# Products of constants around the transposes of x at the end of a hybrid decoder step on eight cores

## The chip, the cores and the metric

The kernel runs as one program on all 8 cores of a Trainium2 chip. No core talks to another; each computes its own rows of the output. The metric is the device time of the slowest core in microseconds (us). The kernel before took 250.83 us in the median of three runs (250.62 to 251.38). A change of under 0.3% (0.75 us) can't be told from none.

Engines: TensorE (PE in the profile; PEld are its weight loads) multiplies matrices, VectorE (DVE) and ScalarE (ACT) work on the results, GpSimd (POOL) does a little arithmetic and starts some transfers, SyncE (SP) starts the others. TensorE's clock is granted by the chip: 1.00 in a row of the profile is 2.4 GHz, 0.50 is 1.2 GHz.

## The reference

One step of a one-layer decoder with two parallel mixers, a gated merge and a gated per-layer embedding. Cut to what matters for this change, its last lines are:

```
h = rmsnorm(x, g_pre)
... = split(h @ w_in)                      # queries, keys, values, gates of both mixers
u_a = (o_a * silu(za)) @ w_br_a ; u_b = (o_b * silu(zb)) @ w_br_b
merged = sigmoid(ga) * u_a + sigmoid(gb) * u_b
x = x + rmsnorm(merged @ w_out, g_post)
x = x + sigmoid(x @ w_ple_gate) * rmsnorm(p_i @ w_ple, g_ple)
```

There are 512 prompt rows and 8 sample rows of 1024 channels. Each core owns 64 prompt rows and one sample row, held twice (66 rows in all).

## The kernel before

All products with large weights are done in three parts to keep 32-bit accuracy: a weight tile of 128 x 1024 numbers arrives by DMA (w_raw), ScalarE rounds it (w_hi, L962), VectorE takes the rest (w_lo, L1144), and TensorE adds hi*hi, hi*lo and lo*hi (L606). 76 such tiles stream through rings of buffers in the order of a list, SCHED, which every engine walks; it sets each engine's program order, and semaphores tie the engines together. Its last entries are `"br0", "br1", "tm0", "out0", "tm1", "out1", "ple", "tx0", "tx1", "e", "fin0", "fin1"`:

- out0, out1: merged @ w_out, into two banks of PSUM.
- ple: p @ w_ple, 2 tiles, 12 products of 512 columns. It is the last work that TensorE has before the residual.
- VectorE, meanwhile, waits for the sums of squares of out, computes the inverse root (L1303 to L1308), scales by g_post (L1488, L1490) and adds the residual: x_own in two halves of 512 channels (L1494), each of which raises the semaphore x1.
- tx0, tx1: TensorE transposes the halves of x_own, 4 pieces of 66 x 128 each (L772), into a bank of PSUM. ScalarE rounds them to m_hi (L1013), VectorE takes the rest, m_lo (L1331), and raises ml after a tiny memset (L1334).
- e: VectorE computes the inverse root for the embedding and scales it (L1500).
- fin0, fin1: x @ w_ple_gate, 4 tiles each. fin0 is 24 products of 512 columns into one bank; it waits for ml = 3 (the first half of x) and, after 12 products, for ml = 4 (the second). fin1 is 48 products of 256 columns into two banks. A sigmoid on ScalarE (L1129, L1132) and two steps on VectorE (L1507, L1508) follow each bank, then a store.

TensorE starts the whole program with 6 products of constants (start_clock, L641), for no reader. An fp32 product like these is two passes in the profile, so 12 rows; a product of L606 is one. The banks sc[0] and sc[1] hold attention scores; their last use is long before the end of the list.

Of the kernel before, what the change touches and what calls it, by code (L numbers as in the profile page):

```python
# [73 lines left out]
GRP = 512  # L74
# [32 lines left out]
SCORES = ["rs0", "rs1", "A0", "A1", "A2", "A3", "B0", "B0n", "B1", "B1n"]  # L107
# [122 lines left out]
def build(nc, A, O):  # L230
    with ExitStack() as ctx:
        cursor = [nc.sbuf_base + 31 & ~31]

        def sb(name, shape, dt=F32):
            size = int(np.prod(shape[1:])) * 4 + 31 & ~31
            t = nc.alloc_sbuf_tensor_at(name, shape, dt, offset=cursor[0])
            cursor[0] += size
            return t

        def bank(name):  # L240
            return ctx.enter_context(nc.psum_tensor(name, [P, 512], F32))

        def sem(name):
            return ctx.enter_context(nc.semaphore(name))
# [3 lines left out]
        sc = [bank(f"sc{i}") for i in range(2)]  # L248


        const = sb("const", [P, C_COLS])
        ident, ones = const[:, C_IDENT:C_IDENT + P], const[:, C_ONES:C_ONES + P]
# [66 lines left out]
        start = cursor[0]  # L319
# [56 lines left out]
        s_scf = [sem(f"s_scf{i}") for i in range(2)]  # L376
# [4 lines left out]
        tile_done, n, count = {}, 0, 0  # L381
# [200 lines left out]
        def _(pe):  # L582
            mm = nc.tensor.matmul
# [7 lines left out]
            def open_turn(turn):  # L591
                k = TURN[turn]
                if k >= NTR:
                    pe.wait_ge(s_used[k % NTR], k // NTR)
                return tr[k % NTR]
# [41 lines left out]
            def start_clock():  # L637
# [3 lines left out]
                    ins = mm(sc[0][:, 0:GRP // 2], kv_past[:, 0, GRP // 2:GRP // 2 + P], kv_past[:, 0, 0:GRP // 2], start=True, stop=True)  # L641
                ins.then_inc(S["started"], 1)

            def mean_squares():
                pe.wait_ge(S["const"], 16)
                pe.wait_ge(S["acc"], DC - 1)
                b = open_turn("ms")
                for i, c0 in enumerate((0, P, 2 * P, 3 * P, NT - P)):
                    ins = mm(b[:, i:i + 1], sq_sum[:, c0:c0 + P], ones[:, 0:1], start=True, stop=True)
                ins.then_inc(S["use"], 1)  # L650
# [117 lines left out]
            def to_channels(turn, pieces):  # L768

                b = open_turn(turn)  # L770
                for k, src in enumerate(pieces):
                    ins = nc.tensor.transpose(b[:, k * OWN:(k + 1) * OWN], src, ident[0:OWN, 0:OWN])  # L772
                ins.then_inc(S["use"], 1)
# [5 lines left out]
            def values_to_tokens(turn, v, jobs):  # L779
                for j in jobs:  # L780
                    emptied(pe, j)
                b = open_turn(turn)
                for k in range(KB):
                    ins = nc.tensor.transpose(b[:, k * P:(k + 1) * P], v[:, LEAD_IN + k * P:LEAD_IN + (k + 1) * P], ident)  # L784
                ins.then_inc(S["use"], 1)
# [55 lines left out]
            for s in SCHED:  # L841
# [3 lines left out]
                elif s in ("KA0", "rs"):  # L845
                    pass
                elif s == "ms":
                    mean_squares()
                elif s[:3] == "gen":
                    bias_product(s)  # L850
# [14 lines left out]
                elif s == "tKO":  # L865
                    emptied(pe, "KO")
                    to_channels(s, [kvO_tok[:, p * P:(p + 1) * P] for p in range(2 * BP)])
                elif s[:2] == "tx":
                    pe.wait_ge(S["x1"], int(s[2]) + 1)
                    to_channels(s, [x_own[:, c * P:(c + 1) * P] for c in range(4 * int(s[2]), 4 * int(s[2]) + 4)])  # L870
                elif s[:3] == "vtA":
                    values_to_tokens(s, vA[:, int(s[3]), :], JOBS_OF["VA" + s[3]])
                elif s == "vtB":
# [721 lines left out]
```

## Time and profile before

| what | value |
|---|---|
| median of three runs | 250.83 us (250.62 to 251.38) |
| the profiled execution | 250.86 us |
| its span on the slowest core (core 5) | 249.1 us |
| spans of cores 0, 1, 2, 3, 4, 6, 7 | 247.9, 245.9, 247.3, 247.7, 245.1, 245.7, 247.0 us |
| TensorE busy | 228.0 us (92%), 1418 matmul rows |
| VectorE busy | 165.0 us (66%) |
| ScalarE busy | 130.2 us (52%) |
| DMA, mean | 203 GB/s |

The span is the time from a core's first to its last instruction; the device time is 1.76 us more than the longest span. A line of the page gives the granted clock of TensorE in 40 equal slices (6.2 us each) of core 5, in tenths, where 9 is 90% or more:

```profile
PEclk9999999999999999999999999999988999799599
```

### The profile page before, as it was taken

The numbers are of one execution on the slowest core, as the hardware profiler recorded it, in microseconds if no ns is written. First come the engines' busy times: TensorE is split into PE (matmuls) and PEld (weight loads), VectorE is DVE, ScalarE is ACT, GpSimd is POOL, SyncE is SP. The second block draws the span as 40 slices with busy tenths as digits, with TensorE's granted clock in tenths as the row PEclk, the third lists the DMA queues.
The fourth block names the chain that finished last, engine by engine and source line by source line (L and its number), as shares of the span: only waits on it lengthen the run. The fifth ranks groups of instructions, "written<-read, shape, count | busy, mean of one in ns | idle before, by whom it ended". The sixth has DMA issues, their size and how long they took to land.

```text
span 249.1 us, 3756 instructions; the slowest of 8 cores (245.1 to 249.1 us)
## 1 busy us (share of the span) xinstructions
PE 228.0 (92%) x1418; PEld 171.1 (69%) x1418; DVE 165.0 (66%) x297; ACT 130.2 (52%) x196; POOL 38.0 (15%) x52
## 2 busy tenths in 40 slices
PE   7697999988999999989999999997999994996994
PEld 5487949945986969676969969964672652553573
DVE  1586997987435714740385868649975499779762
ACT  3768278326325512842371267553974395392821
POOL 2031179200000018494000000000000030000000
PEclk9999999999999999999999999999988999799599
DMA  4997859999903837999989978967557259995001
GB/s 99 293 267 269 238 154 277 178 217 304 323 18 120 251 137 182 285 225 168 184 146 294 330 282 243 313 216 213 208 170 244 95 150 282 353 203 150 0 1 42
DMA packets 17302, 50.60 MB, mean 203 GB/s; under 512 B 4689, under 2 KB 4949, under 8 KB 17140
## 3 DMA queue, kind: packets, MB, share of 16 engines
q1 hardware_dynamic: 14836, 43.12, 59.2%
q0 software_dynamic: 2160, 7.21, 12.6%
q8 instruction: 11, 0.18, 0.3%
q14 instruction: 7, 0.06, 0.1%
q10 hardware_dynamic: 288, 0.04, 0.1%
HBM read 49.38 MB, written 3.32 MB: 212 GB/s over the span
## 4 chain that ended last, share of the span: by engine, by line
PE 56%; DVE 23%; ACT 7%; issue 5%; DMA 4%; SPq 3%; DVEq 0%; ACTq 0%
PE pj L606 41%; DVE w_lo L1144 11%; ACT w_hi L962 4%; DMA xT<-in_xT 4%; SPq L468 3%; PE tr L835 2%; PE tr L943 2%; PE sc L796 1%; PE tr L772 1%; PE sc L795 1%; PE tr L784 1%; DVE probT L1292 1%; PE tr L816 1%; PE tr L619 1%; PE sc L806 1%
## 5 line engine op out<-in xcount | busy, mean ns | idle before, releaser
L1144 DVE TENSOR_TENSOR w_lo<-w_raw,w_hi 128x1024 fp32r<-128x1024 f32 x75 | 89.3, 1220 | 27.0 <-ACT w_hi L962 26.8
L962 ACT ACTIVATE w_hi<-w_raw 128x1024 fp32r<-128x1024 f32 x75 | 76.6, 1051 | 26.3 <-PE pj L606 22.2
L606 PE MATMUL pj<-h_hi,w_hi 128*128 128x258 f32 (+2 forms) x224 | 64.3, 287 | 1.1 <-DVE w_lo L1174 1.1
L606 PE MATMUL pj<-h_hi,w_lo 128*128 128x258 f32 (+2 forms) x224 | 63.1, 282 | 0.0
L606 PE MATMUL pj<-h_lo,w_hi 128*128 128x258 f32 (+2 forms) x224 | 62.8, 281 | 0.0
L606 PEld LDWEIGHTS pj<-h_hi,w_hi 128*128 128x128 f32 x224 | 42.4, 189 | 4.1 <-issue 1.5
L606 PEld LDWEIGHTS pj<-h_lo,w_hi 128*128 128x128 f32 x224 | 42.6, 190 | 0.0
L606 PEld LDWEIGHTS pj<-h_hi,w_lo 128*128 128x128 f32 x224 | 42.5, 190 | 0.0
L606 PE MATMUL pj<-w_hi,h_hi 128*66 128x512 f32 x72 | 28.9, 402 | 1.0 <-DVE w_lo L1144 1.0
L606 PE MATMUL pj<-w_hi,h_lo 128*66 128x512 f32 x72 | 28.3, 394 | 0.0
L606 PE MATMUL pj<-w_lo,h_hi 128*66 128x512 f32 x72 | 28.3, 392 | 0.0
L606 PE MATMUL pj<-w_hi,m_hi 128*66 128x512 f32 (+1 forms) x40 | 15.4, 385 | 2.7 <-DVE st_a L1334 2.2
L1033 ACT ACTIVATE prob<-prob,neg_max 128x512 f32<-128x512 f32 (+1 forms) x6 | 4.7, 778 | 23.9 <-DVE neg_max L1261 15.4
L606 PEld LDWEIGHTS pj<-w_hi,h_hi 128*66 128x66 f32 x72 | 9.8, 136 | 9.6 <-DVE w_lo L1144 2.3
L606 PE MATMUL pj<-w_lo,m_hi 128*66 128x512 f32 (+1 forms) x40 | 15.5, 387 | 0.0
L606 PE MATMUL pj<-w_hi,m_lo 128*66 128x512 f32 (+1 forms) x40 | 15.3, 382 | 0.0
L606 PEld LDWEIGHTS pj<-w_hi,h_lo 128*66 128x66 f32 x72 | 9.8, 136 | 6.8
L606 PEld LDWEIGHTS pj<-w_lo,h_hi 128*66 128x66 f32 x72 | 9.8, 137 | 5.6
L562 POOL DMA_DIRECT2D x_own<-in_xo x1 | 0.6, 598 | 82.5 <-PE pj L606 82.5
L1169 DVE SCALAR_TENSOR_TENSOR h_lo<-xT,g_pre,h_hi 128x514 fp32r<-128x514 f32 x8 | 6.0, 752 | 6.8 <-ACT h_hi L970 6.8
L606 PEld LDWEIGHTS pj<-w_hi,m_hi 128*66 128x66 f32 x40 | 6.0, 150 | 6.0 <-issue 4.5
L1261 DVE CUSTOM_DVE_ANT_0 prob<-mask,sc 128x512 f32<-128x512 f32 x4 | 2.7, 682 | 10.4 <-PE sc L796 10.4
(299 smaller groups left out, 323.1 us busy)
## 6 DMA issues: line engine op xcount, KB each, us to landing
w_raw<-in_w SPq DMA_DIRECT2D x75, 512.0 KB, 7.0
xT<-in_xT SPq DMA_DIRECT2D x8, 257.0 KB, 7.5
out_buf<-in_buf POOLq DMA_DIRECT2D x6, 256.0 KB, 11.8
out_buf<-in_buf POOLq DMA_DIRECT2D x3, 254.0 KB, 12.6
toep<-gen_dram POOLq DMA_DIRECT2D x4, 176.0 KB, 9.1
w_raw<-in_w SPq DMA_DIRECT2D x2, 256.0 KB, 6.9
kv_buf<-in_buf POOLq DMA_DIRECT2D x2, 256.0 KB, 6.7
x_own<-in_xo POOLq DMA_DIRECT2D x1, 264.0 KB, 5.7
```

Source lines behind the costliest of these rows:

```text
L468: sp.dma_start(xT[:, c, :], A["xT"][:, c, :]).then_inc(s_x[c], 16)
L606: ins = mm(out, lhs[a], rhs[b], start=first and i == 0, stop=last and i == 2)
L619: return mm(out, col.to_broadcast([P, P]), ident, start=True, stop=True)
L772: ins = nc.tensor.transpose(b[:, k * OWN:(k + 1) * OWN], src, ident[0:OWN, 0:OWN])
L784: ins = nc.tensor.transpose(b[:, k * P:(k + 1) * P], v[:, LEAD_IN + k * P:LEAD_IN + (k + 1) * P], ident)
L835: ins = mm(b[:, 0:P], v[:, p, k, :], probT[u % 2][:, k, :], start=k == 0, stop=u < AP_ and k == KB - 1)
L943: ins = mm(b[0:AH, 0:AW], prob_s[:, p * AH:(p + 1) * AH], kv_past[:, p, AW:2 * AW], start=p == 0, stop=p == PAGES - 1)
L962: af(hi_of(n)[:, :], raw(n)[:, :], ACT.Copy).then_inc(S["hi"], 1)
L1033: af(prob[u % 2][:, 0:w], prob[u % 2][:, 0:w], ACT.Exp, bias=nm, scale=-1.0, accum_out=den[:, 0, u % 2:u % 2 + 1]).then_inc(S["ex"], 1)
L1144: V.tensor_tensor(lo_of(n)[:, :], raw(n)[:, :], hi_of(n)[:, :].bitcast(F32), ALU.subtract).then_inc(S["lo_v"], 1)
L1169: V.scalar_tensor_tensor(h_lo[:, c, :], xT[:, c, :], g_pre[:, c:c + 1], h_hi[:, c, :].bitcast(F32), ALU.mult, ALU.subtract).then_inc(S["hl ...
L1261: tt(out=prob[i][:, 0:SEQ], in0=mask[:, :], in1=b[:, :], scale=-1.0, scalar=3e38, op0=ALU.add, op1=ALU.min, accum_out=nm(0)).then_inc(S["m ...
```

## The change

A new helper issues products of two constants: the identity matrix times the first 256 columns of the constant block (the identity and a square of ones), into sc[0], where nobody reads them. TensorE issues five before the transposes of the first half of x, one between the two halves' transposes, and two behind the second. Ahead of the five it waits until the readers of both score banks have emptied them. Nothing is changed on the other engines.

```
@@ -641,6 +641,11 @@
+            def keep_running(count):
+
+                for i in range(count):
+                    mm(sc[0][:, 0:GRP // 2], ident, const[:, 0:GRP // 2], start=True, stop=True)
+
@@ -866,8 +871,13 @@
                 elif s[:2] == "tx":
+                    if s == "tx0":
+                        for k in range(2):
+                            pe.wait_ge(s_scf[k], len(SCORES) // 2)
+                        keep_running(5)
                     pe.wait_ge(S["x1"], int(s[2]) + 1)
                     to_channels(s, [x_own[:, c * P:(c + 1) * P] for c in range(4 * int(s[2]), 4 * int(s[2]) + 4)])
+                    keep_running(1 if s == "tx0" else 2)
```

In TensorE's row of instructions, before, between the last products of ple (p_hi, p_lo are the two parts of p, pj2 its bank) and the first of fin0 (m_hi, m_lo are the parts of x, pj3 its bank) stand only the transposes (L772):

```order
L606 MATMUL pj2<-w_hi4_81,p_hi_171 66x512
L606 MATMUL pj2<-w_lo4_152,p_hi_171 66x512
L606 MATMUL pj2<-w_hi4_81,p_lo_172 66x512
L772 MATMUL tr1<-const_49,x_own_167 128x66 x4
L772 MATMUL tr0<-const_49,x_own_167 128x66 x4
L606 MATMUL pj3<-w_hi6_94,m_hi_165 66x512
L606 MATMUL pj3<-w_lo6_96,m_hi_165 66x512
```

After, at the same place, with the waits of each row (what was L772 is L777; the new products are L647; s_x1 is x_own's semaphore, s_ml that of m_lo):

```order
L606 MATMUL pj<-w_hi_81,p_lo 66x512
L647 MATMUL sc<-const 128x256 [waits s_scf1,s_scf0]
L647 MATMUL sc<-const 128x256 x4
L777 MATMUL tr<-const,x_own 128x66 [waits s_used1,s_x1]
L777 MATMUL tr<-const,x_own 128x66 x3
L647 MATMUL sc<-const 128x256
L777 MATMUL tr<-const,x_own 128x66 [waits s_used0,s_x1]
L777 MATMUL tr<-const,x_own 128x66 x3
L647 MATMUL sc<-const 128x256 x2
L606 MATMUL pj<-w_hi_94,m_hi 66x512 [waits s_lo_v,s_ml,s_free3]
```

Nothing is reordered: eight products (16 passes) are put in at three places, and no other row of any engine moves.

## Rows read from the trace of the kernel before

**Rows 1.** Waits of TensorE, core 5: us in total, times, longest us.

```profile
PE tr L772 <- DVE x_own L1494: 2.4, 1, 2.4
```

**Rows 2.** Span and mean granted clock of four cores.

```profile
core 0: 247.9 us, clock 0.966
...
core 2: 247.3 us, clock 0.979
core 3: 247.7 us, clock 0.972
...
core 5: 249.1 us, clock 0.973
```

**Rows 3.** Chain that ended last, core 5, 225 to 249.1: start, us, what.

```profile
229.36 0.67 DVE x_own L1494
...
230.08 1.36 PE tr L772 x8
...
231.96 12.81 PE pj L606 x66
```

**Rows 4.** Core 5: stretch, us, busy PE PEld DVE ACT POOL, PEclk, DMA share, GB/s.

```profile
227.50:229.50 2.00, 0.16 (x1) 0.00 (x0) 1.82 (x8) 0.00 (x0) 0.00 (x0) 1.00 0.15 35
...
231.50:236.50 5.00, 4.54 (x11) 2.63 (x12) 3.91 (x13) 4.88 (x10) 0.00 (x0) 0.50 0.00 0
...
239.50:245.40 5.90, 5.90 (x50) 5.61 (x48) 1.51 (x3) 0.97 (x2) 0.00 (x0) 1.00 0.08 23
```

**Rows 5.** The same of core 2, whose clock did not fall here.

```profile
232.40:237.90 5.50, 5.50 (x24) 3.26 (x25) 4.58 (x12) 5.38 (x10) 0.00 (x0) 1.00 0.00 0
237.90:243.70 5.80, 5.80 (x49) 5.54 (x47) 3.34 (x5) 1.21 (x3) 0.00 (x0) 1.00 0.08 23
```

**Rows 6.** Timeline of TensorE, core 5: start, us, what.

```profile
227.26 0.40 PE L606 MATMUL pj<-w_hi,p_lo 128*66 128x512 f32 x1
...
232.84 0.63 PE L606 MATMUL pj<-w_hi,m_lo 128*66 128x512 f32 x1
233.27 0.63 PE L606 MATMUL pj<-w_hi,m_hi 128*66 128x512 f32 x1
...
245.18 0.28 PE L606 MATMUL pj<-w_hi,m_lo 128*66 128x256 f32 x1
```

**Rows 7.** The same of core 2.

```profile
227.90 0.40 PE L606 MATMUL pj<-w_hi,p_lo 128*66 128x512 f32 x1
230.72 0.46 PE L772 MATMUL tr<-const,x_own 66*128 66x66 f32 x4 [2.42 <-DVE x_own L1494]
231.38 0.47 PE L772 MATMUL tr<-const,x_own 66*128 66x66 f32 x4 [0.20 <-DVE x_own L1494]
232.37 0.42 PE L606 MATMUL pj<-w_hi,m_hi 128*66 128x512 f32 x1 [0.51 <-issue]
...
243.45 0.28 PE L606 MATMUL pj<-w_hi,m_lo 128*66 128x256 f32 x1
```

**Rows 8.** Passes of fp32 products, core 5: timeline, then L641's ns.

```profile
27.55 1.05 PE L619 MATMUL sc<-const,rs 128*128 128x128 f32 x8
28.44 0.28 PE L660 MATMUL sc<-const,rs 128*128 128x2 f32 x2
...
L641 PE MATMUL sc<-kv_past x12: 379/632/796, 1.3 to 5.4; 128*128 128x256 f32 x12
```

**Rows 9.** Core 5, 8 to 12 us.

```profile
8.00:12.00 4.00, 2.52 (x19) 2.12 (x20) 2.72 (x5) 3.24 (x7) 0.00 (x0) 1.00 1.01 320
```

**Rows 10.** L921 on cores 0 and 2; last ple product, cores 0 and 3.

```profile
L921 PE MATMUL tr<-selfq_a,const x8: 163/163/170, 170.8 to 171.0; 128*8 128x1 f32 x8
...
L921 PE MATMUL tr<-selfq_a,const x8: 163/163/171, 174.2 to 174.4; 128*8 128x1 f32 x8
...
226.14 0.40 PE L606 MATMUL pj<-w_hi,p_lo 128*66 128x512 f32 x1
...
225.81 0.40 PE L606 MATMUL pj<-w_hi,p_lo 128*66 128x512 f32 x1
```

## The prediction

> **What bounds the kernel now.** I read the spans of the cores first, then the chain of waits of the slowest core, then the granted clock by stretch, and at last TensorE's timeline on a core whose clock fell and on one whose clock did not. The end is set by core 5 with 249.1 us; cores 0, 2 and 3 end at 247.9, 247.3 and 247.7 [rows 2]. From 230 us on the chain of core 5 is TensorE alone: eight transposes of x_own (1.36 us), then the 12.81 us of the gate products [rows 3]. What stands ahead of the transposes is VectorE making x_own, and TensorE waits 2.4 us for it, the longest single wait of the end [rows 1].
>
> The reader is to see what that wait costs besides itself. On core 5 the clock is 1.00 while TensorE waits (0.16 us busy of 2.00), then 0.50 for all of 231.5 to 236.5, and 1.00 again at the end [rows 4]. In the low stretch a product of 512 columns takes 0.43 us from start to start (232.84 to 233.27) [rows 6]. Core 2 has the same wait (2.42 us) [rows 7], but its clock stays at 1.00 and its 24 products of fin0 take 5.50 us, 0.23 us each [rows 5]. So the two cores show the same code with and without the fall:
>
> - core 5, last product of ple to last product of fin1: 245.18 - 227.26 = 17.92 us [rows 6]
> - core 2, the same: 243.45 - 227.90 = 15.55 us [rows 7]
>
> The fall costs 17.92 - 15.55 = 2.37 us. On core 2 TensorE is busy in every us from 232.4 on [rows 5], so at full clock nothing else, neither the splitting of the last weight tiles nor a transfer, stands behind it in line: no new wait appears when the clock is held.
>
> **The change, part by part.** It takes nothing away. It adds eight fp32 products of 256 columns, two passes each.
>
> One pass: eight passes of 128 columns go from 27.55 to 28.44, 0.11 us each, their weight loads hidden [rows 8]; 256 columns are twice that, 0.22 us, so a product is 0.44 us. The slowest passes of that very shape, at the start of the program, took 796 ns and the fastest 379 ns from start to end [rows 8]; a single duration holds the pipeline's tail too, so I take the start-to-start value and keep the duration as the upper bound. At half clock I double: 0.44 us a pass, as 0.43 against 0.23 for the products of L606.
>
> 1. The five ahead of tx0: 10 x 0.22 = 2.2 us, inside the 2.42 us of waiting. On core 2 they would run from about 228.1 to 230.3, and the transposes start at 230.72: cost nothing, with 0.4 us to spare. What hides them is VectorE's work on x_own; without this cover they would cost 2.2 us. The wait on both score banks costs nothing either: the last scores are used long before. Behind it in TensorE's queue stand only these products and the transposes.
> 2. The one between tx0 and tx1: the four transposes of a half take about 0.3 us to issue (0.46 us less most of one's own tail [rows 7]). So on core 2 the product runs from 231.0 to 231.5, and tx1, ready at 231.38 [rows 7], starts about 0.1 us late. The second half is wanted only after 12 products of fin0 (2.8 us later), so this by itself costs nothing, but it pushes the next two.
> 3. The two behind tx1: tx1 at 231.5 plus 0.3, then 4 x 0.22 = 0.9, so they end at 232.7. fin0 started at 232.37 [rows 7]. This costs 0.3 us on the chain of every core. Bounds: 0, if the queue gives back what the 0.51 us of issue time ahead of fin0 holds [rows 7], and 1.0 us, if passes take nearly twice as long.
> 4. The clock. With the eight in place, TensorE idles about 0.4 us ahead of tx0 instead of 2.4, and hardly between the transposes. I take it that the clock then stays at 1.00 through fin0. The evidence is on the same core: from 8 to 12 us TensorE was busy for 2.52 of 4.00 us, with waits between, and the clock was 1.00 [rows 9]. And products of constants do count as work: those of L641 ran at 796 to 379 ns, the spread of a clock that rises while nothing else runs [rows 8]. Gain: 2.37 us on core 5, nothing on core 2. Bounds: nothing gained, if the clock falls all the same, to 2.4 us, all of it.
>
> The Trainium skill, page "TensorE: Matmul & The Clock Gate", section "A second HAM failure mode: psum-queue depth-cycling", speaks against step 4: a kernel that idles TensorE for short moments between groups of products, often enough, has its clock go down and up again, although no single gap is long. By it the short gaps that stay around the transposes could be enough, and the time would be that of rival B below. The stretch of 8 to 12 us does not bear it out: gaps like these with a clock of 1.00.
>
> **The sum.** It goes by core, since the slowest counts. Each core keeps the time of its last ple product and gets core 2's 15.55 us behind it, plus 0.3, plus what follows the last product (3.9 us on core 5: 249.1 - 245.18).
>
> - core 5: 227.26 + 15.55 + 0.3 + 3.9 = 247.0
> - core 2: 227.90 + 15.55 + 0.3 + 3.9 = 247.6
> - core 0: 226.14 [rows 10] gives 245.9; core 3: 225.81 [rows 10] gives 245.6. The other four ended ahead of core 2 before (245.1 to 247.0 in the table of the profile), and can only be 0.3 later.
>
> So the end passes from core 5 to core 2, and the longest span goes from 249.1 to 247.6, by 1.5 us and not by 2.4. The profiled execution took 250.86 us, 1.76 more than its span, and lies on the median of 250.83. 247.6 + 1.76 = 249.36; since in another execution the late core may be one that gains the full 2.1, I say 249.3 us.
>
> **Rivals.**
>
> A, the forecast: the clock holds, 249.3 us; own range 248.6 (full gain of 2.37 - 0.3 on the slowest core gives 248.8, and less than 0.3 of cost a little more) to 250.1 (step 3 at its upper bound).
>
> B: the clock falls all the same and comes back as late as before. For it: a short stretch of waiting is left at tx0 and at fin0, and what decides the fall isn't seen in the profile; core 2 and core 5 had the same wait and different clocks. Against it: rows 9. Time: 250.86 + 0.3 = 251.2 us.
>
> C: the end is set by a core that has lost its time further up. From L921 to the last product of ple core 0 takes 226.14 - 170.8 = 55.3 us and core 2 takes 227.90 - 174.2 = 53.7 [rows 7, 10]: there is an earlier stretch in which a core can lose 1.6 us more. Core 2 came latest to L921; in an execution where it also loses these 1.6 us, it ends at 247.6 + 1.6 = 249.2, and the kernel at 251.0, no better than now. For it: the cores differ by 3.4 us at L921. Against: the three runs before lie within 0.8 us, so the bad cases do not fall together often. More likely it shifts the median by a few tenths.
>
> D, slower: TensorE is at half clock already while it runs the added products. Then the five take 10 x 0.44 = 4.4 us from 227.5 on, and end at 231.9 instead of 230.08; four transposes at half clock 0.6, the one product 0.9, four transposes 0.6, the two 1.8: fin0 starts at 235.8 instead of 231.96, 3.8 us later, and gains nothing. 250.86 + 3.8 = 254.7 us. It decides from the point where the clock falls before x_own is there. For it: the clock does fall soon after. Against: it was at 1.00 through the wait [rows 4], with TensorE idle; now it is busy.
>
> That the products might not run, or run elsewhere, is excluded by TensorE's order: they stand directly ahead of and behind the transposes.
>
> **How the numbers follow.** A 0.79, B 0.08, C 0.07, D 0.06. A measurement of this kernel can't tell less than 0.3% (0.75 us, so 250.1 to 251.6) from no change. A is faster by more than that: 0.79. B (0.3 us slower) and C count as the same: 0.15. D is slower: 0.06. The range from 248.4 to 250.7 takes in A and most of the way to C and leaves out B, D and the worst of C, under two tenths.
>
> **What would show it.** The granted clock between the last ple product and the last of fin1 is 1.00 on all cores, and their distance is about 15.8 us on each, instead of 15.55 (core 2) or 17.92 (core 5). The wait of the transposes for x_own is 0.3 to 0.5 us instead of 2.4. fin0's first product stands about 2.0 us behind tx0's first transpose, 0.3 more than core 2's 1.65. VectorE and ScalarE have the same rows at the same distances from x_own. I am wrong if a stretch of 0.50 remains in fin0 (B), if the products' passes are 0.4 us apart (D or step 3), or if the slowest core's last ple product comes later than 228.5 (C).

## The result and the profile after

The changed kernel takes 249.89 us in the median of 22 runs, the kernel before, run beside it, 251.35 us: 1.46 us less. The ratio is 0.9923, 95% interval 0.9903 to 0.9943, taken over the fast executions alone, which leaves out one of 271.51 us whose slowest core was granted 0.81 of its clock. Of 251.35 us that is 1.9 us less, with an interval of 1.4 to 2.4. So the kernel is faster, clear of the noise, though by under 1%. The forecast was 1.5 us less (249.3 against 250.86), which lies inside the interval, and 249.89 lies inside the range. The profiled execution took 248.65 us.

The spans and mean granted clocks of core 2 and core 5, which answer to [rows 2] (cores 0 and 3: 245.3 and 245.9 us):

```profile
core 2: 246.8 us, clock 0.978
...
core 5: 244.4 us, clock 0.985
```

The slowest is now core 2. The clock line of its page, 40 slices as before, has no 5 at the end any more; the dips that are there (near 11, 185 and 212 us) are in stretches that the change does not touch:

```profile
PEclk9889999999999999999999999999997999799999
```

TensorE's timeline on core 2 (start, us, what), which answers to [rows 6, 7]:

```profile
227.21 0.39 PE L606 MATMUL pj<-w_hi,p_lo 128*66 128x512 f32 x1
227.44 2.32 PE L647 MATMUL sc<-const 128*128 128x256 f32 x10
230.03 0.47 PE L777 MATMUL tr<-const,x_own 66*128 66x66 f32 x4 [0.27 <-DVE x_own L1504]
230.33 0.65 PE L647 MATMUL sc<-const 128*128 128x256 f32 x2
230.82 0.41 PE L777 MATMUL tr<-const,x_own 66*128 66x66 f32 x4
231.06 1.08 PE L647 MATMUL sc<-const 128*128 128x256 f32 x4
231.79 0.58 PE L606 MATMUL pj<-w_hi,m_hi 128*66 128x512 f32 x1
...
243.05 0.28 PE L606 MATMUL pj<-w_hi,m_lo 128*66 128x256 f32 x1
```

The ten passes of the five products go from 227.44 to just before 229.8 and lie inside VectorE's work on x_own; the transposes wait 0.27 us instead of 2.42. From the last product of ple to the last of fin1 it is 243.05 - 227.21 = 15.84 us. Below I call this time the tail.

Core 5, which set the end before, by stretch (us; busy PE, PEld, DVE, ACT, POOL; granted clock; DMA share, GB/s), which answers to [rows 4]:

```profile
224.90:227.50 2.60, 2.36 (x11) 1.71 (x10) 2.42 (x9) 0.00 (x0) 0.00 (x0) 1.00 0.00 0
227.50:229.30 1.80, 1.77 (x15) 1.58 (x15) 1.17 (x4) 0.92 (x3) 0.00 (x0) 1.00 0.00 0
229.30:235.00 5.70, 5.70 (x26) 3.38 (x25) 4.77 (x12) 5.58 (x10) 0.00 (x0) 1.00 0.00 0
```

In the first stretch, the wait for x_own, TensorE is now busy for 2.36 of 2.60 us. In the third, fin0, the clock is 1.00 where it was 0.50. The chain that ended last, on core 2, which answers to [rows 3]:

```profile
229.31 0.67 DVE x_own L1504
...
230.03 0.47 PE tr L777 x4
230.49 0.49 PE sc L647 x2
230.98 0.25 PE tr L777 x4
231.23 0.92 PE sc L647 x4
232.15 10.49 PE pj L606 x66
```

The 66 products that took 12.81 us on core 5 before take 10.49. In exchange 0.49 + 0.92 us of the products of constants stand in the chain; a part of that takes the place of a pause of 0.5 us ahead of fin0 (0.51 us on core 2 [rows 7]).

The tail of each core, read like the one above (start of the last product of fin1 less start of the last of ple), for this kernel and for those of the experiments:

| kernel | tail of the eight cores, us | cores with a stretch of 0.50 in it |
|---|---|---|
| before | 15.55 once, 17.09 to 17.16 four times, 17.92 to 18.00 three times | 7 |
| after (5, 1, 2) | 15.83 to 15.87 | 0 |
| e1 and e5 (5, 0, 0) | 15.53 to 15.57, 16 cores | 0 |
| e2 (0, 1, 2) | 15.99 to 16.02 four times, 17.56, 19.00 to 19.07 three times | 4 |
| e3 (5, 1, 2 of one column) | 17.09 and 17.11, then 18.13 to 18.27 six times | 8 |
| e4 (10, 1, 2) | 17.47 to 17.48 | 0 |
| e8 (3, 0, 0) | 15.52 once, 17.08 to 17.15 seven times | 7 |
| e6, e7, e9, e10 (5, 0, 0, and products further up) | 15.51 to 15.57 on 30 cores, 16.16 and 16.23 on the other two | 0 |

The numbers in brackets are the products ahead of tx0, between the halves, and behind tx1. Each kernel stands here with one profiled execution, that is, eight cores. e1 to e4 and e8 were run only that once, in 249.82, 253.02, 252.33, 250.76 and 249.28 us. The kernel before took 251.19 us beside the first four and, beside e8, 249.94 to 254.08 us; one time can't rank such kernels, so they are told apart by their tails.

### The profile page after: what moved, and what is told of

Same layout as the page of the kernel before. It is cut to its first block, busy times and chain, and to the rows that moved or that the text cites. A ratio compares the mean times of both kernels' runs of the same rounds, so it can differ in the third digit from the quotient of the medians.

```text
span 246.8 us, 3789 instructions; the slowest of 8 cores (244.2 to 246.8 us)
## 1 busy us (share of the span) xinstructions
PE 231.1 (94%) x1434; PEld 174.8 (71%) x1434; DVE 165.3 (67%) x297; ACT 129.8 (53%) x196; POOL 37.5 (15%) x52
## 3 DMA queue, kind: packets, MB, share of 16 engines
HBM read 49.38 MB, written 3.32 MB: 214 GB/s over the span
## 4 chain that ended last, share of the span: by engine, by line
PE 60%; DVE 24%; ACT 7%; issue 5%; DMA 3%; SPq 0%; DVEq 0%; ACTq 0%
PE pj L606 44%; DVE w_lo L1154 11%; ACT w_hi L972 4%; DMA xT<-in_xT 3%; PE tr L840 2%; PE tr L953 2%; PE sc L801 1%; PE sc L800 1%; PE tr L777 1%; PE tr L789 1%; DVE probT L1302 1%; PE tr L821 1%; PE tr L619 1%; PE sc L811 1%; PE pj L627 1%
## 5 line engine op out<-in xcount | busy, mean ns | idle before, releaser
L606 PE MATMUL pj<-w_hi,m_hi 128*66 128x512 f32 (+1 forms) x40 | 14.9, 372 | 2.2 <-DVE st_a L1344 2.2
L606 PE MATMUL pj<-w_hi,m_lo 128*66 128x512 f32 (+1 forms) x40 | 14.5, 363 | 0.0
L606 PE MATMUL pj<-w_lo,m_hi 128*66 128x512 f32 (+1 forms) x40 | 14.5, 362 | 0.0
```

The lines of the kernel that those rows point to most:

```text
L606: ins = mm(out, lhs[a], rhs[b], start=first and i == 0, stop=last and i == 2)
```

## The experiments

My theory: what a core loses in the tail is the low clock, and the clock falls because TensorE streams too little while it waits for x_own. The rivals: being awake is enough; the three products among and behind the transposes do the holding; the short waits that stay would be enough for a fall.

**e1, only the five ahead of tx0.**

```
-                    keep_running(1 if s == "tx0" else 2)
```

> Only the five products ahead of tx0; the one between the halves and the two behind tx1 are gone. The tail below is the time from the last product of ple to the last product of fin1; it was 15.55 us at full clock and up to 18.0 with the fall before the change, and 15.84 on all cores after it. Theory (the five fill the wait, the three only cost): tail 15.55 on all eight cores, clock 1.00 through fin0. Rival (the short waits around the transposes, about 1.2 us in all, are enough for a fall): some cores show a stretch of 0.50 in fin0 and a tail of 17.1 to 17.9.

TensorE's timeline on core 4, the slowest, and the stretches of the tail there:

```profile
228.66 0.39 PE L606 MATMUL pj<-w_hi,p_lo 128*66 128x512 f32 x1
228.89 2.32 PE L647 MATMUL sc<-const 128*128 128x256 f32 x10
231.49 0.46 PE L777 MATMUL tr<-const,x_own 66*128 66x66 f32 x4 [0.28 <-DVE x_own L1503]
232.15 0.47 PE L777 MATMUL tr<-const,x_own 66*128 66x66 f32 x4 [0.20 <-DVE x_own L1503]
233.13 0.42 PE L606 MATMUL pj<-w_hi,m_hi 128*66 128x512 f32 x1 [0.51 <-issue]
...
244.22 0.28 PE L606 MATMUL pj<-w_hi,m_lo 128*66 128x256 f32 x1
```

```profile
231.50:233.10 1.60, 0.92 (x8) 0.64 (x8) 1.09 (x3) 0.84 (x3) 0.00 (x0) 1.00 0.00 0
233.10:238.70 5.60, 5.57 (x24) 3.33 (x25) 4.63 (x12) 5.48 (x10) 0.00 (x0) 1.00 0.00 0
```

The waits of 0.28, 0.20 and 0.51 us are all there and the clock stays at 1.00, on all eight cores. The tail is 15.56 us, that of core 2 before [rows 7], and 0.28 less than with the three others. So with the five in place the three cost 0.3 us and hold nothing.

The prediction weighed a rule of the Trainium skill (page "TensorE: Matmul & The Clock Gate", section "A second HAM failure mode: psum-queue depth-cycling"): short idle moments between groups of products, if they are frequent enough, make the clock swing. These three waits are not enough for that: 0 of 8 cores fell with them here, and 0 of 8 again in e5. In e8, below, the longest wait is 1.15 us and seven of eight cores fall, which agrees with the rule.

The execution took 249.82 us, since core 4 was late well before the tail (its last ple product stands at 228.66, later than on any core in the profiled execution of the kernel before), not in it.

**e2, only the three.**

```
-                        keep_running(5)
```

> Only the one product between the halves and the two behind tx1; the five ahead of tx0 are gone, so TensorE idles 2.4 us again. Theory (the wait of 2.4 us is what makes the clock fall): half of the cores or more fall, tails of 17.1 to 18.2 there. Rival (the three do the holding, the five are spare): clock 1.00 and tail 15.84 on all cores.

Core 3, stretches and timeline:

```profile
227.80:230.30 2.50, 0.20 (x1) 0.00 (x0) 2.32 (x9) 0.00 (x0) 0.00 (x0) 0.99 0.09 17
230.30:230.60 0.30, 0.00 (x0) 0.01 (x1) 0.30 (x2) 0.00 (x0) 0.00 (x0) 0.50 0.00 0
230.60:234.00 3.40, 3.38 (x15) 2.85 (x15) 1.51 (x6) 1.66 (x5) 0.00 (x0) 0.50 0.00 0
```

```profile
230.62 0.67 PE L777 MATMUL tr<-const,x_own 66*128 66x66 f32 x4 [2.62 <-DVE x_own L1503]
231.09 1.17 PE L647 MATMUL sc<-const 128*128 128x256 f32 x2
232.05 0.65 PE L777 MATMUL tr<-const,x_own 66*128 66x66 f32 x4
232.49 2.02 PE L647 MATMUL sc<-const 128*128 128x256 f32 x4
233.94 0.99 PE L606 MATMUL pj<-w_hi,m_hi 128*66 128x512 f32 x1
```

The clock falls while TensorE waits, before the transposes, and the three products then run at half clock: the last four passes go from 232.49 to 233.94 with little else between. fin0 starts 3.32 us behind the transposes, 1.88 us on core 5 before (231.96 - 230.08). Where the clock falls so early the tail is 19.05 us here; the longest seen in the kernel before was 18.00. The theory holds (4 of 8 cores fell, where none falls with the five). Whether the three by themselves spare some cores stays open: 4 of 8 fell with them and 7 of 8 in the kernel before, in one execution of each. The upper end that I gave for the tails, 18.2, was too low by 0.9: I had not added the three products at half clock.

**e3, the same eight products, of one column each.**

```
-                    mm(sc[0][:, 0:GRP // 2], ident, const[:, 0:GRP // 2], start=True, stop=True)
+                    mm(sc[0][:, 0:1], ident, const[:, 0:1], start=True, stop=True)
```

> All eight products at their places, but of 1 column each instead of 256, so the array streams almost nothing. Theory (what counts is how much the array streams while it waits): the clock falls as before the change on most cores, tails 15.6 to 18.0. Rival (any instruction that keeps TensorE's queue awake does it): clock 1.00 everywhere, tail 15.6.

Core 4:

```profile
224.30:226.90 2.60, 1.19 (x11) 1.08 (x9) 2.42 (x9) 0.00 (x0) 0.00 (x0) 1.00 0.41 58
227.00:229.00 2.00, 2.00 (x14) 2.00 (x15) 1.04 (x4) 0.92 (x3) 0.00 (x0) 0.50 0.00 0
```

```profile
224.31 1.17 PE L647 MATMUL sc<-const 128*128 128x1 f32 x10
226.91 0.66 PE L777 MATMUL tr<-const,x_own 66*128 66x66 f32 x4 [1.42 <-DVE x_own L1504]
```

All eight products are issued, and the clock falls on all eight cores. So the instructions as such do not hold it. What e3 does not separate is the columns from the time: products of one column are also over sooner (1.17 us for the ten passes against 2.32) and leave 1.42 us of waiting where the wide ones leave 0.27. A filling of narrow products that lasts as long as the five wide ones was not tried. I had expected tails of 15.6 to 18.0; no core was spared, and the longest was 18.27.

**e4, ten ahead of tx0.**

```
-                        keep_running(5)
+                        keep_running(10)
```

> Ten products ahead of tx0 instead of five, the other three stay. Theory (passes run at 0.22 us, five fit in the wait): the ten take 20 x 0.22 = 4.3 us from the last product of ple, 1.7 us past the point where x_own is there; the transposes are 1.7 us later, clock 1.00, tail 17.5 on every core. Rival (products of constants run ahead in the queue and cost nothing): tail 15.84.

Core 6:

```profile
227.65 0.39 PE L606 MATMUL pj<-w_hi,p_lo 128*66 128x512 f32 x1
227.88 4.48 PE L647 MATMUL sc<-const 128*128 128x256 f32 x20
232.20 0.41 PE L777 MATMUL tr<-const,x_own 66*128 66x66 f32 x4
```

Twenty passes take 232.20 - 227.88 = 4.32 us, 0.216 each: the term of the sum was 0.22. The tail is 17.48 us on every core, 1.64 more than with five. What is issued beyond the wait is paid in full.

**e8, three ahead of tx0.** As e1, with `keep_running(3)`.

> Three products ahead of tx0 instead of five, nothing else: they fill 1.3 of the 2.4 us. Theory (it is how much TensorE streams over the stretch that counts, so part of the filling does most of it): clock 1.00 and tail 15.55 on all cores, or all but one or two. Rival (an unbroken stream up to the transposes is needed): tails of 17.1 and more on half of the cores.

Core 2, of the seven that fell, and then core 6, the one that did not:

```profile
225.90:228.50 2.60, 1.52 (x7) 0.97 (x6) 2.42 (x9) 0.00 (x0) 0.00 (x0) 1.00 0.02 5
228.50:230.20 1.70, 0.93 (x9) 0.69 (x9) 1.15 (x3) 0.87 (x3) 0.00 (x0) 1.00 0.00 0
...
231.20:234.60 3.40, 3.40 (x10) 1.80 (x9) 2.86 (x8) 3.28 (x6) 0.00 (x0) 0.50 0.00 0
```

```profile
228.40:231.00 2.60, 1.47 (x8) 0.96 (x6) 2.42 (x9) 0.00 (x0) 0.00 (x0) 1.00 0.04 10
231.00:232.60 1.60, 0.91 (x8) 0.64 (x9) 1.08 (x3) 0.85 (x3) 0.00 (x0) 1.00 0.03 10
232.60:238.20 5.60, 5.58 (x25) 3.35 (x26) 4.63 (x12) 5.48 (x10) 0.00 (x0) 1.00 0.00 0
```

Here I was wrong: half a filling does not do most of it. Seven of eight cores fell, as before the change. What is better is that all seven lose 1.6 us and none 2.4. The form of my rival, an unbroken stream, is not right either, since e1 has three short waits and holds. Nor does the length of a single wait decide by itself. Here 1.13 to 1.15 us are left ahead of the transposes, and seven cores fell; in e6, e7, e9 and e10 TensorE waits 1.14 to 1.17 us ahead of the transposes of merged, and no fall follows on any of their 32 cores. Core 5 of e6:

```profile
204.58 0.46 PE L781 MATMUL tr<-const,merged 66*128 66x66 f32 x4 [1.15 <-DVE merged L1389]
```

Four products were not tried.

**e5, the kernel of e1, timed.**

> The kernel with only the five products ahead of tx0, timed. Theory (the three others cost 0.3 us and hold nothing): tail 15.55 on every core, ratio to the kernel before 0.991 (0.9923 less 0.3 of 251 us). Rival (one look was luck, in some executions the short waits let the clock fall): ratio 0.993 or above, and a tail over 17 on some core.

Ratio 0.9912, interval 0.9876 to 0.9947; tail 15.53 to 15.57 on all cores. The 0.3 us is seen in the traces on all 16 cores of e1 and e5. The times alone can't tell it from the 0.9923 of the full change.

**e6 and e10, five more ahead of out0** (and five ahead of tx0, without the three, as in e1). TensorE has a second wait of this kind, 2.2 us ahead of out0 for the first half of m_lo; the low stretch behind it stands on core 5 of the changed kernel too:

```profile
206.90:209.20 2.30, 0.16 (x1) 0.00 (x0) 2.25 (x5) 1.20 (x2) 0.00 (x0) 1.00 1.00 265
209.80:213.20 3.40, 3.40 (x10) 1.82 (x9) 2.72 (x4) 1.06 (x1) 0.00 (x0) 0.50 1.00 345
```

```
                 if s[:3] == "out":
...
+                    if s == "out0":
+                        for k in range(2):
+                            pe.wait_ge(s_scf[k], len(SCORES) // 2)
+                        keep_running(5)
                     pe.wait_ge(S["ml"], int(s[3]) + 1)
...
-                    keep_running(1 if s == "tx0" else 2)
```

> The five ahead of tx0, and five more of the same products ahead of out0, where TensorE waits 2.2 us for the first half of m_lo and the clock falls on every core behind it. Theory (the same mechanism there): no stretch of 0.50 in out0 and out1; from the first transposes of merged to the last product of ple 17.9 us instead of 19.5; ratio 0.985. Rival (there the weight tiles' splitting or their DMA is next in line): the stretch at 1.00 but 19 us or more, TensorE waiting for w_lo, ratio 0.990.

> The kernel of e6 once more, beside e9 on the same chip, to see which of the two is faster and whether the 0.9893 of e6 was its true size. Theory (the second filling saves 1.75 us on every core): ratio 0.984 to 0.986. Rival (weight tiles that land late take a part back, as on one core of e6, where x_own was 0.7 us late): ratio 0.988 to 0.990.

Core 5 of e6:

```profile
206.00:208.30 2.30, 2.30 (x12) 1.90 (x10) 2.28 (x3) 1.48 (x2) 0.00 (x0) 1.00 0.96 322
208.30:211.00 2.70, 2.70 (x13) 1.55 (x12) 2.56 (x5) 0.86 (x1) 0.00 (x0) 1.00 1.03 341
```

No core has a stretch of 0.50 in out0 and out1. From the first transposes of merged to the last product of ple it takes 17.75 to 17.79 us on all 16 cores of both executions, where the changed kernel took 19.47 to 19.53 (core 2: 227.21 - 207.68): 1.7 us gained on every core. The ratio was 0.9893 (0.983 to 0.9955) in e6 and 0.9849 (0.9769 to 0.993) in e10. The two intervals hold both theory and rival; the second measurement lies on the theory's number, 0.984 to 0.986, but does not exclude the rival's. The rival's mechanism is there as well, but rare: on core 0 of e6 and core 4 of e10 a weight tile landed late, and the tail was 16.23 and 16.16 us. ScalarE's row for it on core 0 of e6:

```profile
223.83 1.06 ACT L975 ACTIVATE w_hi<-w_raw 128x1024 fp32r<-128x1024 f32 x1 [1.18 <-DMA w_raw<-in_w]
```

VectorE splits this tile before it begins with the inverse root of out, so x_own is late and TensorE waits again for 0.98 us. With out0 and out1 1.7 us shorter, the weight stream is the next in line on some cores: 2 of 16 here, none of the 16 of e7 and e9.

**e7 and e9, the fall near 185 us as well.** There TensorE runs products of 1 to 8 columns (sprob) and waits 0.4 us. e7 and e9 are e6 with more products ahead of them: e7 puts in one, e9 three (`keep_running(3)` in place of the 1):

```
                 elif s == "sprob":
+                    for k in range(2):
+                        pe.wait_ge(s_scf[k], len(SCORES) // 2)
+                    keep_running(1)
```

> As e6, and one product ahead of the transposes of sprob (near 181 us), where TensorE runs products of 1 to 8 columns and waits 0.4 us; the clock falls behind it on most cores. Theory (streaming in that stretch, not idle time alone, decides): one product of 0.43 us takes the place of the wait; the fall becomes rarer, ratio 0.001 to 0.005 under e6. Rival (one product is too little against 2 us of tiny products): the falls stay as often, and the ratio is that of e6 or up to 0.002 above it.

> As e7 (five products ahead of tx0, five ahead of out0), with three products ahead of the transposes of sprob instead of one. In e6 and in e7 five of eight cores still had a fall behind sprob; from L921 to the first transposes of merged it took 32.54 us without a fall and 34.16 with one. Theory (streaming over the stretch decides, one product was too little): no fall there on any core, and 32.54 plus 0.9 us for the two products that no wait hides, 33.4 on all eight; ratio about 0.983. Rival (products of 1 to 8 columns and their waits around it make it fall all the same): 35 us on half of the cores, ratio 0.988 or above.

One product changes nothing that can be seen: five of eight cores fall behind sprob in e7; without it, it is six of eight before the change, five after it, five in e6 and seven in e10, which has the kernel of e6. With three none falls, and the stretch from L921 to the first transposes of merged takes 33.34 to 33.35 us on all eight cores, where it was 32.54 without a fall, 34.16 with one, and 35.8 on single cores (before, e6, e10) where the clock stayed low twice as long. So the filling costs 0.8 us and mostly saves 1.6 or 0. Ratio of e7 0.985 (0.9807 to 0.9893), of e9 0.9851 (0.9754 to 0.9947), beside 0.9849 for e10 on the same chip as e9. By its ratio e7 lies 0.004 under e6, as its theory asked; but the same kernel gave 0.9893 in e6 and 0.9849 in e10, so that this is no more than the noise, and the number of falls decides for the rival. e9 went as I expected by mechanism (0.983 was the ratio expected), but no gain is seen in its time: products that no wait hides pay for what they save.

## Why the prediction held, step by step

**The five hidden, 0.22 us a pass.** Right: 10 passes inside the wait, 0.216 us each by e4, 0.27 us of waiting left (0.4 forecast).

**The one and the two behind it, 0.3 us.** Right in the sum: tail 15.84 against 15.55; e1 takes the same 0.28 away again. tx1 started 0.79 us behind tx0 instead of 0.66, the 0.1 us that was forecast. The sign that I gave for it was off: fin0's first product was to stand 2.0 us behind tx0 and stands 1.76 behind it (231.79 - 230.03), 0.1 and not 0.3 later than on core 2 before. The rest shows at the second product, 1.90 us behind tx0 on core 2 before (232.62 - 230.72) and 2.19 after (232.22 - 230.03), for the first is recorded while the last passes of constants still run (0.58 us long instead of 0.42).

**The clock is held.** Right on all eight cores, and on all 64 of the kernels with five or more products ahead of tx0 (after, e1, e4 to e7, e9, e10). e3 shows that bare instructions do not hold it, and e8 that the amount of filling matters. The evidence that I had ahead of it was weak. From 8 to 12 us the clock was 1.00 in the execution that I read, around two waits of 1.1 us [rows 9]. In the profiled execution after the change the same core comes to the same stretch behind a wait of 2.14 us, and its granted clock from 8 to 12 us is 0.57. Between 7 and 16 us the clock fell on 16 of the 96 cores of the twelve profiled executions of this case, and on none in that of before; that [rows 9] show no fall is in part luck. With [rows 9] I took three products to be enough in e8; they were not. L641 [rows 8] is no better: its passes ran at 796 to 379 ns, but the granted clock of the profile reads 1.00 from 0 to 6 us, so that a rising clock is not shown there.

**The sum by cores.** The result agrees with it, but does not test it closely. 1.5 us were forecast; the medians give 1.46 and the ratio 1.9, with an interval of 1.4 to 2.4. The sum was made from one execution of before, in which one core in eight was spared (core 2) and each of the seven others lost 1.5 to 2.4 us. Whether a spared core sets the end as often as in it is not known; 2.1 us (17.92 - 15.84), the full gain of a core like core 5, lies inside the interval too. In the profiled execution core 2 is the last core, as the sum has it, with 246.8 us instead of 247.6; it came to its last ple product at 227.21 instead of 227.90, which is spread and not an effect of the change. In absolute time the forecast of 249.3 was 0.6 too low, since the kernel before itself had a median of 251.35 over 22 runs and not 250.83.

**The rivals.** B (the clock falls all the same) did not occur, and e1 removes one of its grounds, the short waits. The other, that the profile does not show what decides the fall, stands: core 2 was spared with the same wait as the others. C (a core that lost its time further up) is real as a spread: e1's execution ended at 249.82 us because of core 4, which came to its last ple product at 228.66. D (the products themselves at half clock) did not occur in the change, but e2 shows its price: 19.05 us of tail. It was nearer than the prediction took it to be. Its "Against", that the clock was at 1.00 through the wait, rests on [rows 4], which end at 229.50, while the wait ends at 230.08. On core 5 the clock fell at about 229.83, before the transposes, with TensorE idle; on core 1 it fell at about 230.41, 2.7 us behind its first transposes (227.72). The rows of before, first of core 5 and then of core 1 (the last number but two is the clock; 0.67 and 0.82 are the quarters of a us in which it fell):

```profile
229.75:230.00 0.25, 0.00 (x0) 0.00 (x0) 0.25 (x2) 0.00 (x0) 0.00 (x0) 0.67 0.00 0
230.00:230.25 0.25, 0.17 (x2) 0.17 (x3) 0.25 (x2) 0.00 (x0) 0.00 (x0) 0.50 0.00 0
```

```profile
230.25:230.50 0.25, 0.25 (x3) 0.14 (x1) 0.00 (x0) 0.18 (x2) 0.00 (x0) 0.82 0.23 66
```

## What to carry to other kernels

Where a core's TensorE waits a few us for another engine, read the granted clock of the stretch behind the wait and not only the wait: here 2.4 us of waiting cost 1.6 to 2.4 us more in the products after it, on seven of eight cores. Products that nobody reads can fill such a wait, if they fill enough of it (five of 256 columns held the clock here, three did not, nor did eight of one column), and no more than the wait hides, since each one beyond it costs its full 0.43 us. Compare cores: one whose clock was spared shows what the repaired stretch will take (15.55 us on core 2 before, 15.53 to 15.57 in e1 and e5). A stretch whose clock held in one execution can fall in the next, so read several cores and executions before you call a wait harmless.

## What was not expected of the hardware

- Three products in the wait (1.3 of 2.4 us) spared no more cores than none at all: 7 of 8 fell in both, in one execution of each.
- The price of a fall in the tail comes in two steps, about 1.6 and 2.4 us, and no value between them was seen before the change. It goes by when the clock falls: on cores 0, 3 and 5 it fell 0.1 to 0.3 us ahead of the transposes, 11 products of fin0 were slow (0.43 us apart), and the tail was 17.92 to 18.00 us; on cores 1, 4, 6 and 7 it fell 2.4 to 2.8 us behind the first transposes, 7 or 8 products were slow, and the tail was 17.09 to 17.16. The seven cores that fell in e8 are all of the second kind.
- Near 185 us, too, the filling works all at once: one product leaves the falls about as they were (5 of 8 cores with it, 5 to 7 of 8 without), three end them on all eight.
